# Attention stage of a hybrid decoder layer: five lent ring banks in long rounds, bias and maximum in one instruction, decays issued later

### What is the reference?

```python
def sparse_attend(q, k_sel, v_sel, valid):           # prompt: top 256 causal keys; sample: paged past + new
    s = jnp.einsum('bthd,btkhd->bthk', q, k_sel).astype(jnp.float32) * (HEAD_DIM ** -0.5)
    s = jnp.where(valid[:, :, None, :], s, -jnp.inf)
    p = jax.nn.softmax(s, axis=-1).astype(v_sel.dtype)
    return jnp.einsum('bthk,btkhd->bthd', p, v_sel)

# HGRN2: S_t = diag(f_t) S_{t-1} + (1-f_t) i_t^T, o_t = S_t^T silu(q_h), blocked in chunks
def step(S, inp):
    qc, kc, vc, lc = inp
    cum = jnp.cumsum(lc, axis=1)
    o_inter = jnp.einsum('bthk,bhkv->bthv', qc * jnp.exp(cum), S)
    rel = jnp.where(causal[None, :, :, None, None], cum[:, :, None] - cum[:, None, :], -jnp.inf)
    a = jnp.einsum('bthk,bshk,btshk->bhts', qc, kc, jnp.exp(rel))
    o_intra = jnp.einsum('bhts,bshv->bthv', a, vc)
    ...
```

### Which lines change?

It does four things. (1) In long rounds banks 1 and 3 join the ring once the R that reads them is behind: from the third ring entry after an R in the list, the bank that this R empties may be handed out, and its first user waits for that R (`att_max`). The waits of the next Q move from `att_biased` to `att_max`. (2) R becomes one VectorE instruction that adds the bias, multiplies by -1 and keeps the row minimum; the exponentials take scale -1. (3) The copy of an S does the same with its own minimum, and the separate maximum goes. (4) `decays(l)` is issued one level later, behind group 1 of that level rather than behind the last group of the level before.

```diff
+        HUGE = 3.0e38
...
-        RING_LONG, RING_SHORT = [4, 5, 6], [4, 5, 6, 1, 3]
-        ring_bank_no, before_in_bank, borrowed, latest, turn = {}, {}, {}, {}, {}
-        of_round = -1
+        ring_bank_no, before_in_bank, after_bias, borrowed, latest, turn = {}, {}, {}, {}, {}, {}
+        of_round, free, fresh, coming = -1, [4, 5, 6, 1, 3], {}, {}
+        ring_seen, RING_LAG = 0, 3
         for e in plan:
             if e[0] == "Q":
                 of_round += 1
-                borrowed[of_round] = [latest.pop(b) for b in (1, 3) if b in latest]
+                long = att_pairs[of_round][0] >= 4
+                borrowed[of_round] = [latest.pop(b) for b in (1, 3) if b in latest] if long else []
+                free = [4, 5, 6] if long else [4, 5, 6, 1, 3]
+                fresh, coming = {}, {}
+            elif e[0] == "R" and long:
+                coming[1 + 2 * (e[1] % 2)] = ring_seen + RING_LAG, e[1] + 1
             if e in ring_no:
-                m = min(of_round, NM - 1)
-                free = RING_LONG if att_pairs[m][0] >= 4 else RING_SHORT
+                for b in [b_ for b_ in coming if coming[b_][0] <= ring_seen]:
+                    free, fresh[b] = free + [b], coming.pop(b)[1]
+                ring_seen += 1
                 b = min(free, key=lambda b_: turn.get(b_, -1))
+                if b in fresh:
+                    after_bias[e] = fresh.pop(b)
                 ring_bank_no[e], before_in_bank[e], latest[b], turn[b] = b, latest.get(b), e, ring_no[e]
...
             elif kind == "S":
                 c, w = chunks_s[x]
-                run(copy(Psm[:, c:c + w], o[:, 0:w]), done)
+                run(nc.vector.tensor_scalar(Psm[:, c:c + w], o[:, 0:w], -1.0, HUGE, ALU.mult, ALU.min,
+                                            accum_out=smx[:, x:x + 1]), done)
...
                 if m >= 1:
-                    pe.wait_ge(sem("att_biased"), 2 * m)
+                    pe.wait_ge(sem("att_max"), 2 * m)
...
             def ring2(e):
+                if e in after_bias:
+                    pe.wait_ge(sem("att_max"), after_bias[e])
                 if before_in_bank[e]:
                     pe.wait_ge(*ring_kept(before_in_bank[e]))
...
-                    run(A(p_, p_, ACT.Exp, bias=nm[:, b % 4:b % 4 + 1],
+                    run(A(p_, p_, ACT.Exp, bias=nm[:, b % 4:b % 4 + 1], scale=-1.0,
...
-                    run(A(p_, p_, ACT.Exp, bias=snm, accum_out=srs[:, x:x + 1]), sem("smp_exp"))
+                    run(A(p_, p_, ACT.Exp, bias=snm, scale=-1.0, accum_out=srs[:, x:x + 1]), sem("smp_exp"))
...
-                    run(V.tensor_tensor(p_[:, 0:nk], bank(2 * (b % 2), 2)[:, 0:nk], mb_p[:, moff[i]:moff[i + 1]], ALU.add),
-                        sem("att_biased"))
-                    run(V.tensor_reduce(nm[:, b % 4:b % 4 + 1], p_[:, 0:nk], AX.X, ALU.max, negate=True),
-                        sem("att_max"))
+                    run(V.tensor_tensor_reduce(out=p_[:, 0:nk], in0=bank(2 * (b % 2), 2)[:, 0:nk],
+                                               in1=mb_p[:, moff[i]:moff[i + 1]], scale=-1.0, scalar=HUGE,
+                                               op0=ALU.add, op1=ALU.min, accum_out=nm[:, b % 4:b % 4 + 1]), sem("att_max"))
...
-                    run(V.tensor_reduce(snm, smx[:, 0:5], AX.X, ALU.max, negate=True), sem("smp_max"))
+                    run(V.tensor_reduce(snm, smx[:, 0:5], AX.X, ALU.min), sem("smp_max"))
...
                     ring_copy(dve, run, V.tensor_copy, e)
-                    if kind == "S":
-                        c, w = chunks_s[x]
-                        run(V.tensor_reduce(smx[:, x:x + 1], Psm[:, c:c + w], AX.X, ALU.max), ch)
...
                     scale(l + 1, g)
-                if 0 <= l + 1 < LEVELS:
-                    decays(l + 1)
+                    if l >= 0 and g == 1:
+                        decays(l)
```

### What does the profiler show before the change?

The page is one execution under the profiler, slowest core; times in us unless marked ns, Lnnn a source line. Parts: engine busy times, 40 slices in busy tenths (PEclk is TensorE's granted clock), DMA queues, the critical chain, the costliest instruction groups (busy, mean ns, idle before and its releaser), DMA issues.

```text
span 1576.4 us, 30869 instructions
## 1 busy us (share of the span) xinstructions
PE 1498.0 (95%) x11512; PEld 1374.0 (87%) x11512; DVE 1002.1 (64%) x1708; ACT 520.2 (33%) x991; POOL 529.6 (34%) x564
## 2 busy tenths in 40 slices
PE   9999999999999999999798888888899999999999
PEld 9999989999999999999555666566888999998998
DVE  6367544799999999200677778776985656019222
ACT  6256454111231100110355555553104602334111
POOL 6422343354532235342112222221563255233110
PEclk9999999999999999999999999999999999999999
DMA  6021232023143222210766667756015543222111
GB/s 223 7 75 56 78 102 83 30 96 111 70 153 111 82 98 95 67 58 1 283 202 208 212 231 249 234 189 235 2 56 164 170 142 122 83 67 94 53 37 34
DMA packets 116758, 183.79 MB, mean 117 GB/s; under 512 B 23105, under 2 KB 76162, under 8 KB 116610
## 3 DMA queue, kind: packets, MB, share of 16 engines
q1 hardware_dynamic: 104834, 146.69, 27.7%
q0 software_dynamic: 11776, 35.14, 6.9%
HBM read 147.95 MB, written 33.83 MB: 115 GB/s over the span
## 4 chain that ended last, share of the span: by engine, by line
PE 81%; DVE 9%; ACT 3%; issue 3%; DMA 1%; POOL 1%; SPq 0%; ACTq 0%; DVEq 0%; POOLq 0%
PE PS L1068 28%; PE PS L1478 13%; PE PS L1145 7%; PE PS L1075 7%; PE PS L1109 3%; PE PS L1340 3%; PE PS L1249 2%; PE PS L1277 2%; PE PS L1321 2%; PE PS L1268 2%; PE PS L1285 2%; PE PS L1297 2%; ACT buf L1743 2%; PE PS L1308 1%; DVE buf L2011 1%
## 5 line engine op out<-in xcount | busy, mean ns | idle before, releaser
L1955 DVE TENSOR_SCALAR_CACHE_REDUCE buf<-buf,buf 128x384 f32<-128x384 f32 (+6 forms) x224 | 243.4, 1152 | 1.1
L1068 PE MATMUL PS<-hn_lo,w_hi 128*128 128x384 f32 x720 | 234.8, 326 | 0.0
L1068 PE MATMUL PS<-hn_hi,w_lo 128*128 128x384 f32 x720 | 234.7, 326 | 0.0
L1068 PE MATMUL PS<-hn_hi,w_hi 128*128 128x384 f32 x720 | 234.6, 326 | 0.0
L898 POOL TENSOR_TENSOR w_lo<-buf,w_hi 128x512 fp32r<-128x512 f32 (+1 forms) x153 | 220.1, 1439 | 12.1
L894 POOL CAST w_hi<-buf 128x2048 fp32r<-128x2048 f32 (+2 forms) x43 | 77.8, 1809 | 414.8 <-DMA buf<-in_w_in_dram 139.0
L667 POOL DMA_DIRECT2D buf<-in_cache_v_dram x128 | 69.5, 543 | 286.0 <-PE PS L1321 175.8
L1478 PE MATMUL PS<-w_hi,mix_hi 128*128 128x256 f32 (+1 forms) x576 | 163.8, 284 | 1.0 <-DVE mix_lo L2139 1.0
L1478 PE MATMUL PS<-w_lo,mix_hi 128*128 128x256 f32 (+1 forms) x576 | 162.2, 282 | 0.0
L1478 PE MATMUL PS<-w_hi,mix_lo 128*128 128x256 f32 (+1 forms) x576 | 162.1, 281 | 0.0
L1743 ACT ACTIVATE buf<-PS 128x512 f32<-128x512 f32 (+4 forms) x200 | 101.6, 508 | 136.9 <-PE PS L1277 88.6
(11 more groups left out here) (283 smaller groups left out, 3478.8 us busy)
## 6 DMA issues: line engine op xcount, KB each, us to landing
buf<-in_cache_k_dram SPq DMA_DIRECT2D x128, 256.0 KB, 4.1
buf<-in_cache_v_dram POOLq DMA_DIRECT2D x128, 256.0 KB, 4.3
buf<-in_w_in_dram SPq DMA_DIRECT2D x26, 1024.0 KB, 5.9
gates_scratch<-buf SPq DMA_DIRECT2D x40, 544.0 KB, 2.9
buf<-gates_scratch SPq DMA_DIRECT2D x40, 544.0 KB, 4.9
buf<-in_x_prompt_dram SPq DMA_DIRECT2D x16, 512.0 KB, 4.1
out_dram<-buf SPq DMA_DIRECT2D x34, 128.0 KB, 1.7
out_dram<-buf SPq DMA_DIRECT2D x2, 2048.0 KB, 7.8
```

The lines of the kernel that those rows point to most:

```text
L1068: last = mm(ps[0:min(w, P), 512 * j:512 * j + tn], wt[:, k, P * half:min(w, P * half + P)], xt_[:, k, t0:t0 + tn], start=m == 0, stop=m == ...
L1955: run(V.tensor_scalar(marks[j][0:r], v, t, None, op, ALU.add, accum_out=CN[0:r, j:j + 1]), ch, wait=j == NJ - 1)
```

### How long did it take before?

| | us |
|---|---|
| median of 3 runs (1580.28 to 1582.29) | 1581.55 |
| the profiled execution | 1578.02 |
| its span, first to last instruction | 1576.4 |
| TensorE busy | 1498.0 (95%) |
| VectorE busy | 1002.1 (64%) |
| ScalarE busy | 520.2 (33%) |
| GpSimd busy | 529.6 (34%) |

### What happened to the run time?

Change in run time: -2.3%.

The changed kernel takes 1544.76 us (median of 4 runs, 1543.29 to 1545.36) against 1581.65 us (4 runs, 1580.28 to 1582.29): a ratio of 0.9766, 95% interval 0.975 to 0.9783, so 36.9 us less. The forecast was 1553 us with a range of 1540 to 1571. The profiled execution took 1545.36 us with a span of 1543.8, 32.7 us less than that of before; where the 32.7 lie is read from the two traces, each stage from one TensorE start to the next.

What follows compares the result with a forecast made beforehand. In attention TensorE was held by waits for banks that ScalarE's copies free (25.3 of 30.8 us idle). Gains of 27 (middle), 1 (start) and 0.5 (decays) make 28.5 us: 1553 us from 1581.55, range 1540 to 1571.

Steps and rivals of the forecast that it cites:

- The middle: Attention from 799.5 to 1060 us: 70% of 38.6 us of idle time and lost clock saved, 27 us; bounds 12 and 38.6.
- The second pair: Attention pair where P(2,2) waits 1.19 us for T's bank, no clock lost: all 1.7 us of idle would go.
- Part 1: One VectorE instruction for R in attention: 39.5 us less VectorE work, R at 896 elements taking 1.23 us.
- Part 2: The copy of S keeps its minimum: 18.3 us less VectorE work, no gain in itself, shorter chain to X.
- Part 3: Lent banks in attention: K(3,3) no longer depends on ScalarE; the added wait on the maximum is costed at nothing.
- the fourth rival: The wait on the maximum stops TensorE in every long round: 1620 us, chance 0.04.
- The start: Attention from 753.6 to 799.5 us: 5.5 us gained against 2 lost to earlier value transfers, taken as 1 gained.
- The third rival: Page loads become late in attention, about 1.4 us for each of seven samples, no gain early on: 1564 us, chance 0.08.
- Part 4: Decays moved in the HGRN2 levels, VectorE being the bound there: 0.5 us gained, cost at most 2.42.
- The first rival: The fused R runs at the scan's rate, VectorE keeps R's 96.7 us, banks still help: 1560 us, chance 0.10.
- the second: Rival: ScalarE takes over, its copies still behind exponentials; a third of 38.6 saved, 14 us in all: 1567, chance 0.12.
- the fifth: Rival: TensorE's idle time only moves, nothing over 3 us is left: 1580 us, chance 0.03.

### Why was the prediction right, and where it was off?

**The sum.** 28.5 us forecast against the profiled execution, 32.7 measured in it and 36.9 in the medians. The sign, the place and the order of the parts held; three terms were mis-sized. That the sum came as near as it did is in part luck: in the profiled execution the middle gave 9.0 us more than forecast, and HGRN2 took 5.6 us where 0.5 of gain stood in the sum. One sign of being wrong that the prediction names did come, the stretch shrank while HGRN2 grew; it took 5.6 us, not the gain.

**The middle: 27 forecast, 36.0 measured.** The mechanism was as described: lent banks, K's gap gone, short waits at O and P. Two things were small. The room was taken as idle time plus clock, 38.6 us, but busy time shrank as well: TensorE's work went from 232.35 us in those 263.14 to 219.26 with the same 2596 matmuls, 13.1 us. The clock accounts for about 0.03 x 263 = 7.9 of it, and some 5 us are left that were not idle on the page. The second pair shows this alone, at a clock of 1.00 both times: 19.80 became 17.39, 2.4 us, of which 1.68 was idle; its "busy" fell by 0.7 when its gaps went, the longest of them 1.19. The ends of matmuls are modelled, so ahead of each gap some of the wait seems to have been counted as work; that this is the reason is only argued. The other: the share of 70% came from a first pair that would keep 1.8 us of its idle time; it kept 17.58 - 16.30 = 1.28. The other five of its kind kept 1.25 to 1.29 each, and the pairs of the second kind almost nothing, which makes up the 7.9 us left.

**Part 1: 39.5 us of VectorE forecast, 42.9 measured** (48.5 + 48.2 - 48.5 - 5.3). The 0.053 us for reducing along the way, taken from L1955, is not there; only the reading is. At 896 elements R takes 1.09 + 0.08 = 1.17 us, 1.23 were forecast.

**Part 2: "no gain in itself" was the wrong step.** The busy time was right, 18.3 forecast and 20.4 measured (23.7 - 3.3), but alone it is worth 10.8 us. The shorter chain to X in the same paragraph, 0.65 of it from this part and 2 x 1.0 from the fused R, was a gain and had not been priced: it brings the sample exponential and so ScalarE's copy ahead, and 0.45 us of the 2.14 us gap go with this part alone. The other share is clock: four of the five lower stretches of the middle are gone in that trace, 6.8 of the 11.4 us by which its middle is shorter. That trace is of an execution 4.9 us under the median, so the split is less sure than the sum. I had put all of this down to the banks, so the total suffered less than the attribution.

**Part 3, the added wait: nothing forecast, nothing measured.** No wait of TensorE names L2024 in the middle. The run without the delay prices the fourth rival's mechanism: 14.2 us of waits for VectorE and 18.1 us of time. So the delay is what covers the wait; a delay of one or two entries wasn't run.

**The start: 1 forecast, 1.8 measured.** Both halves were seen: the 3.63 us gap for VectorE went, and TensorE waited 3.32 us for key pages. The reason given for that half was wrong. The value loads start 11.50 us after the first Q in place of 13.80, 2.3 us sooner and not some 4 (their first issues stand at 767.48 and 768.66 us), and the pages come no later for it. In the kernel before the same pages end a wait at 770.66 us:

```profile
770.66 1.24 PE L1285 MATMUL PS<-buf,buf 128*128 128x128 f32 x8 [0.44 <-DMA buf<-in_cache_k_dram]
```

That is 15.80 us after the first Q (754.86), against 15.63 in the changed kernel. TensorE is simply there sooner, and the wait for VectorE became a wait for pages. The third rival, late pages in the middle, did not come: 254 GB/s there and no wait for a page. **The end: 0 forecast, 1.6 measured.** This can't be told from nothing: the run without the moved decays, with the same attention, has 28.6 us there, the kernel before 28.8 and the changed kernel 27.1.

**Part 4: 0.5 gained forecast, 1.4 lost in the levels.** The price was taken from the product as it stood, 2.42 us. I looked at what VectorE waits for and not at who runs beside it: in its new place it meets GpSimd's scaling of the keys, and takes 3.60. The bound "at most its 2.42" held in the levels.

**Not in the sum at all: the recurrence, 4.2 us longer.** A stretch of 13.6 us at half clock follows the 2.0 us gap ahead of it. The gap is as long before, where the clock was 0.97 behind it, and with the gap filled the clock is 1.00. I had read the clock only in the stage where the gain was sought; a gap at a stage's border that costs little before can cost more after. What lengthens the stretch stays open.

The first rival fell with L2024's 757 ns, the second with the idle time of the middle (23 of 30.8 us gone), the fifth with the time.

### What carries over to other kernels?

When one in-order queue waits for another engine's copies, price each edit by the wait that it shortens, not by the busy time that it removes: without the banks, 20 us off VectorE brought 10.8 and 43 more brought 7.8. Such waits can also cost clock, and then half a microsecond off one gap may be worth two, but not each time. A stage's room is idle time, lost clock, and some of what a page of the profile calls busy. Before a VectorE instruction with two SBUF inputs is moved, look at GpSimd's timeline at its new place. When an engine gets ahead, look at the transfers that it then comes too early for; and before a shorter wait is called the work of an edit, see which side of it moved, the one that waits or the one waited for.

### What did the runs show of the hardware?

- Gaps of the same length ahead of K came with either clock: of five of 2.14 or 2.15 us in the kernel before, four were followed by a stretch at the lower clock and one was not; of three of 1.69 us with the copy's maximum alone, one was. A gap of 2.0 us ahead of the recurrence was followed by a clock of 0.97, 0.93 or 0.88 in the recurrence, with the same work, and with 13 matmuls in it by 1.00.
